# Output matmuls of two scan steps formed together on alternating column tiles

## Chip, cores and metric

One Trainium2 chip, one core. The metric is the device time of one execution in microseconds (us), as the median of repeated runs.

## The reference

The program is a chain of six transformer-like blocks on 256 tokens of width 1024, in float32. The change lies in one of them, the bidirectional state-space mixer (S5) of block 1, which for each direction computes a drive, a linear recurrence and an output:

```python
bu = lax.complex(jnp.einsum('bsgp,gnp->bsgn', u, b_bar.real),
                 jnp.einsum('bsgp,gnp->bsgn', u, b_bar.imag))
a = jnp.broadcast_to(lam_bar, bu.shape)

def combine(e1, e2):
    a1, x1 = e1
    a2, x2 = e2
    return a1 * a2, a2 * x1 + x2

_, hs = lax.associative_scan(combine, (a, bu), axis=1, reverse=reverse)
c = lax.complex(c_re.astype(f32), c_im.astype(f32))
return jnp.einsum('gpn,bsgn->bsgp', c, hs).real
```

`y_fwd + y_bwd + d_skip * h` then goes through gelu and a gated linear unit. There are 64 groups of 16 channels with 64 complex states each.

## The kernel before

The scan stage goes through 32 steps `q = (kt, j)`; a step holds two groups (128 states on the partitions) for both directions and both halves of the time axis (C = 128). In each step TensorE forms the drives in PSUM, VectorE turns them by a table of cosines and sines, which ScalarE makes, and runs four real scans into `g`, GpSimd turns the result back (two multiplications into `prod`, then a subtraction and an addition into `H`), and TensorE multiplies `H` by the output tables `cT` into 32 partitions of a PSUM bank, on the column tile `32 * j`. `g` and `H` have two buffers (`q % 2`), the drives three banks. The drives of steps q+2 and q+3 are issued together, on two row tiles in turn, ahead of the output matmuls of an even q. GpSimd may write `H` of step q once the output matmuls of q-2 are done (`s_y`), and reads the tables that ScalarE may overwrite only afterwards. After the fourth step of a tile `kt`, two matmuls (`own`) add the last term and VectorE takes the tile out.

Of the kernel before, what the change touches and what calls it, by code (L numbers as in the profile page):

```python
# [774 lines left out]
NP = ST // 2  # L775
C = T // 2
# [310 lines left out]
def s5(k, t):  # L1087


    order = [(kt, j) for kt in range(KT) for j in range(4)]  # L1090
    s_bu, s_y, s_tab = k.s5_bu, k.s5_y, k.s5_tab
    s_bm, s_parts = k.s5_bm, k.s5_parts
    s_free, s_scan, s_prod, s_out = k.s5_free, k.s5_scan, k.s5_prod, k.s5_out
    kd, tab, g, prod, H = t.kd, t.tab, t.g, t.prod, t.H
# [8 lines left out]
    def cidx(kt, j, d):  # L1103
        return d * (ST // 2) + kt * 4 + j

    with stage(k) as block:

        @block.tensor
        def _(pe):
            def lag0(n):  # L1110
                pe.wait_ge(k.s5_bn_here[min(n, 2)].s, 32 if n < 2 else 64)
                for i in range(LAG0_CHUNK):
                    c = n * LAG0_CHUNK + i
                    rows = slice(32 * (c % 4), 32 * (c % 4) + 32)
                    for a in range(2):
                        mm = pe.matmul(k.ps[rows, LAG0_BANK, c // 4 * 32:c // 4 * 32 + 32], t.own_inputs(n)[a][:, i, :],
                                       t.cT[:, 0, a, c, :, :].rearrange("p a b -> p (a b)"),
                                       start=(a == 0), stop=(a == 1), tile_position=(0, 32 * (c % 4)))
                mm.then_inc(k.s5_lag0.s, 1)

            def drives(q):

                if q % 4 == 0:
                    pe.wait_ge(k.norm_out.s, b_h + q // 4 + 1)
                if q >= 2:
                    pe.wait_ge(s_free.s, q - 1)
                mm = {}
                for d in range(2):
                    for a in range(2):
                        for s in range(2):  # L1130
                            for p in (q, q + 1):
                                kt, j = order[p]
                                rows = slice(32 * j, 32 * j + 32)
                                mm[p] = pe.matmul(k.ps[:, DRIVE_BANKS[p % 3], (2 * d + a) * C:(2 * d + a + 1) * C],
                                                  t.bT[rows, int(s == d), a, d, kt, :, :].rearrange("p a b -> p (a b)"),
                                                  k.h[rows, kt, s * C:(s + 1) * C], start=(s == 0), stop=(s == 1), tile_position=(32 * j, 0))
                mm[q].then_inc(s_bu.s, 1)
                mm[q + 1].then_inc(s_bu.s, 1)

            def own(kt):  # L1140

                for s in range(2):
                    mm = pe.matmul(k.ps[:, 2 + kt % 2, s * C:(s + 1) * C], kd[:, s, kt, :], k.h[:, kt, s * C:(s + 1) * C],
                                   start=False, stop=True, skip_group_check=True)
                return mm
            for j in range(KT):
                pe.wait_ge(k.sq_done.s, b_sq + j + 1)
                mm = pe.matmul(k.ps[:, SUM_BANK, 0:T], k.ones[:, :], k.h[:, j, :], start=(j == 0), stop=(j == KT - 1))
            mm.then_inc(k.sum_done.s, 1)
            pe.wait_ge(k.s5v.s, tables_done)  # L1150
            pe.wait_ge(k.s5_masked.s, 8)
            pe.wait_ge(k.x_done.s, b_x + KT)
            for n in range(chunks):
                lag0(n)
            drives(0)
            for q, (kt, j) in enumerate(order):
                if q % 2 == 0 and q + 2 < NP:
                    drives(q + 2)
                if j == 0 and kt >= 2:
                    pe.wait_ge(s_out.s, kt - 1)  # L1160
                if q == 4:
                    pe.wait_ge(k.s5_lag0_out.s, 1)
                pe.wait_ge(s_prod.s, q + 1)
                for d in range(2):
                    near = (1 - d) * C
                    for v in range(2):
                        pe.matmul(k.ps[32 * j:32 * j + 32, 2 + kt % 2, near:near + C],  # L1167
                                  t.cT[:, 0, v, cidx(kt, j, d), :, :].rearrange("p a b -> p (a b)"), H[:, q % 2, v, d * C:(d + 1) * C],
                                  start=(d == 0 and v == 0), stop=False, tile_position=(0, 32 * j), skip_group_check=True)
                for d in range(2):  # L1170
                    far = d * C
                    for v in range(2):
                        mm = pe.matmul(k.ps[32 * j:32 * j + 32, 2 + kt % 2, far + 1 - d:far + C - d],
                                       t.cT[:, 1, v, cidx(kt, j, d), :, :].rearrange("p a b -> p (a b)"),
                                       H[:, q % 2, v, d * C + d:(d + 1) * C - 1 + d], start=False, stop=False,
                                       tile_position=(0, 32 * j), skip_group_check=True)
                if j == 3:
                    if kt == 0:
                        pe.wait_ge(k.s5_lag0_out.s, 1)
                    mm = own(kt)  # L1180
                mm.then_inc(s_y.s, 1)

        @block.scalar
        def _(act):
# [2737 lines left out]
```

## Time and profile before

| | before |
|---|---|
| device time, median of 3 runs | 2483.07 us (2482.04 to 2484.55) |
| the profiled execution, its own time | 2482.38 us |
| its span, first to last instruction | 2480.6 us |
| mean granted TensorE clock over the span | 0.962 |
| first output matmul of the scan stage starts | 288.2 us |
| last output matmul of the scan stage starts | 427.3 us |
| 310 to 330 us: busy PE, DVE, ACT, POOL | 15.44, 19.66, 12.19, 17.90 us; clock 0.88 |
| 330 to 350 us | 18.09, 16.98, 10.83, 17.20 us; clock 0.78 |
| 350 to 370 us | 17.04, 15.96, 10.78, 16.49 us; clock 0.74 |
| 370 to 390 us | 15.09, 18.48, 12.49, 18.32 us; clock 0.91 |
| POOL in 288 to 430 us waits for DVE's scans (L1266) | 5.3 us in 6 waits |
| POOL in 288 to 430 us, wait put down to PE L1173 | 4.6 us in 2 waits |
| DVE in 288 to 430 us waits for drives (PE L1134) | 11.2 us in 6 waits |

PE is TensorE's matmuls, DVE is VectorE, ACT is ScalarE, POOL is GpSimd. The clock is given as a share of full speed: 1.0 is 2.4 GHz, 0.5 is 1.2 GHz. An fp32 matmul stands in the trace as two records, so the eight output matmuls of one step are 16 records, those of L1167 (near half) and L1173 (far half). Matmuls overlap, so one record is longer than the distance to the next. Names in the rows: `s_parts` holds `prod` and `H`, `s_cT` the output tables.

### The profile page before, as it was taken

To read this page: it belongs to the slowest core of one execution; us is meant where nothing else is said; L and a number is where in the kernel's file an instruction comes from. 1 tells how busy PE (TensorE), PEld (TensorE's weight loads), DVE (VectorE), ACT (ScalarE), POOL (GpSimd) and SP (SyncE) were. 2 spreads that over 40 slices of the span, in tenths; PEclk is the share of its full clock that TensorE was granted. 3 is DMA by queue.
4 is the path that set the end of the run, shared out by engine and by line. 5 is a ranking of instruction groups with operands and counts; after the bars stand their busy time and mean duration, and the time that the engine had idled before them with its cause. 6 is when DMAs were issued, how large, how long until landed. Compare 5 with 4: busy or idle time off the path is not lost.

```text
span 2480.6 us, 52063 instructions
## 1 busy us (share of the span) xinstructions
PE 2309.6 (93%) x20530; PEld 2218.5 (89%) x20530; DVE 1563.7 (63%) x2768; ACT 1186.7 (48%) x1956; POOL 780.3 (31%) x682
## 2 busy tenths in 40 slices
PE   7899787999999998899999999899997899999998
PEld 6899776999978988899999999789997898988997
DVE  3779787566631776666566666847667665536665
ACT  4544654544444665544444356544444445534333
POOL 1211588100068554300000037750003565554000
PEclk9999888999999999999999999999998999988999
DMA  4575200455536453455345554335552222223552
GB/s 172 202 200 179 95 1 1 136 195 183 173 125 193 142 140 114 137 186 177 128 162 183 181 164 147 123 99 188 184 186 75 74 78 88 76 86 118 181 192 85
DMA packets 103604, 344.30 MB, mean 139 GB/s; under 512 B 16400, under 2 KB 22064, under 8 KB 102912
## 3 DMA queue, kind: packets, MB, share of 16 engines
q1 hardware_dynamic: 102560, 339.61, 42.2%
q0 software_dynamic: 864, 2.16, 0.4%
q8 instruction: 129, 2.11, 0.4%
q14 instruction: 51, 0.42, 0.1%
HBM read 340.56 MB, written 1.16 MB: 138 GB/s over the span
## 4 chain that ended last, share of the span: by engine, by line
PE 69%; DVE 8%; ACT 4%; issue 2%; SPq 0%; POOL 0%; DMA 0%; DVEq 0%; ACTq 0%; POOLq 0%
PE ps L164 20%; PE ps L165 19%; PE ps L166 19%; ACT hi L102 1%; PE ps L289 1%; PE ps L1571 1%; DVE dr_aq L3338 1%; PE ps L3025 1%; DVE h_low L328 1%; PE ps L2976 1%; PE ps L1581 1%; DVE reciprocal_root L356 0%; PE ps L3018 0%; DVE lo L124 0%; PE ps L1594 0%
## 5 line engine op out<-in xcount | busy, mean ns | idle before, releaser
L164 PE MATMUL ps<-h_high,hi 128*128 128x256 f32 x3384 | 994.5, 294 | 47.1 <-DVE h_low L328 28.5
L165 PE MATMUL ps<-h_low,hi 128*128 128x256 f32 x3384 | 970.6, 287 | 0.0
L166 PE MATMUL ps<-h_high,lo 128*128 128x256 f32 x3384 | 970.2, 287 | 0.0
L102 ACT ACTIVATE hi<-raw 128x1024 fp32r<-128x1024 f32 x623 | 647.8, 1052 | 372.7 <-PE ps L166 371.8
L164 PEld LDWEIGHTS ps<-h_high,hi 128*128 128x128 f32 x3384 | 662.4, 196 | 65.6 <-DVE h_low L328 33.5
L165 PEld LDWEIGHTS ps<-h_low,hi 128*128 128x128 f32 x3384 | 663.2, 196 | 0.7
L166 PEld LDWEIGHTS ps<-h_high,lo 128*128 128x128 f32 x3384 | 662.3, 196 | 0.0
L124 DVE TENSOR_TENSOR lo<-raw,hi 128x1024 fp32r<-128x1024 f32 x422 | 509.7, 1224 | 214.4 <-ACT hi L102 213.9
L141 POOL TENSOR_TENSOR lo<-raw,hi 128x512 fp32r<-128x512 f32 x384 | 495.5, 1316 | 284.0 <-ACT hi L102 283.4
L164 PE MATMUL ps<-hidden_high,hi 128*128 128x256 f32 x1088 | 307.0, 282 | 5.0 <-DVE lo L124 3.3
L165 PE MATMUL ps<-hidden_low,hi 128*128 128x256 f32 x1088 | 308.6, 284 | 0.0
L166 PE MATMUL ps<-hidden_high,lo 128*128 128x256 f32 x1088 | 308.1, 283 | 0.0
L515 ACT ACTIVATE h<-h 128x256 f32<-128x256 f32 x132 | 55.1, 418 | 382.4 <-DVE h L532 382.4
L124 POOL TENSOR_TENSOR lo<-raw,hi 128x1024 fp32r<-128x1024 f32 x9 | 21.5, 2400 | 628.5 <-ACT hi L102 623.7
L164 PEld LDWEIGHTS ps<-hidden_high,hi 128*128 128x128 f32 x1088 | 207.7, 191 | 6.5 <-issue 4.4
L165 PEld LDWEIGHTS ps<-hidden_low,hi 128*128 128x128 f32 x1088 | 205.1, 189 | 0.0
L166 PEld LDWEIGHTS ps<-hidden_high,lo 128*128 128x128 f32 x1088 | 205.1, 188 | 0.0
L313 POOL TENSOR_TENSOR h<-h 128x256 f32<-128x256 f32 x36 | 27.6, 766 | 338.2 <-ACT h L278 335.4
L532 DVE TENSOR_TENSOR h<-ps,reciprocal_root 128x256 f32<-128x256 f32 x132 | 56.0, 424 | 111.7 <-PE ps L166 107.3
L1283 POOL TENSOR_TENSOR s_parts<-s_g,s_cw 128x512 f32<-128x512 f32 x64 | 80.7, 1283 | 19.8 <-DVE s_g L1266 11.9
L538 DVE TENSOR_TENSOR hidden_high<-h 128x256 fp32r<-128x256 f32 x132 | 57.0, 432 | 30.6 <-ACT h L515 30.6
L1167 PE MATMUL ps<-s_parts,s_cT 128*32 128x128 f32 x256 | 41.0, 313 | 31.2 <-POOL s_parts L1289 31.2
(470 smaller groups left out, 3278.2 us busy)
## 6 DMA issues: line engine op xcount, KB each, us to landing
raw<-in_weights SPq DMA_DIRECT2D x623, 512.0 KB, 3.5
at_bias<-bias_group SPq DMA_DIRECT2D x64, 64.0 KB, 2.8
consts<-in_consts SPq DMA_DIRECT2D x1, 1506.5 KB, 8.4
x<-in_x SPq DMA_DIRECT2D x1, 1024.0 KB, 4.8
s_cT<-in_s_b SPq DMA_DIRECT2D x1, 1024.0 KB, 7.5
s_cw<-in_s_c SPq DMA_DIRECT2D x1, 1024.0 KB, 9.5
s_parts<-in_s_bn SPq DMA_DIRECT2D x4, 256.0 KB, 9.3
s_cT<-s_rows POOLq DMA_DIRECT2D x16, 64.0 KB, 9.6
```

The lines of the kernel that those rows point to most:

```text
L102: act.activation(k.hi[:, item % CUT, :], k.raw[:, item % RAW, :], ACT.Copy).then_inc(k.item_rounded, 1)
L124: engine.tensor_tensor(k.lo[:, item % CUT, :], k.raw[:, item % RAW, :], k.hi[:, item % CUT, :].bitcast(F32), ALU.subtract)\
L141: ins = pool.tensor_tensor(k.lo[:, item % CUT, at], k.raw[:, item % RAW, at], k.hi[:, item % CUT, at].bitcast(F32), ALU.subtract)
L164: pe.matmul(out, wh, xh, start=start, stop=False, **more)
L165: pe.matmul(out, wh, xl, start=False, stop=False, **more)
L166: return pe.matmul(out, wl, xh, start=False, stop=stop, **more)
L313: pool.tensor_tensor(k.h[:, 0, :], k.h[:, 0, :], k.h[:, j, :], ALU.add).then_inc(k.sq_added.s, 1)
L515: act.activation(silu[:, b % 2, :], gate[:, b % 2, :], ACT.Silu).then_inc(k.silu_done.s, 1)
L532: dve.tensor_tensor(gate[:, b % 2, :], k.ps[:, gates[b % 2], 0:T], k.rs[:, 0, :], ALU.mult).then_inc(k.gate_done.s, 1)
L538: dve.tensor_tensor(hid_h[:, b % 2, :], silu[:, b % 2, :], up[:, b % 2, :], ALU.mult)
L1167: pe.matmul(k.ps[32 * j:32 * j + 32, 2 + kt % 2, near:near + C], t.cT[:, 0, v, cidx(kt, j, d), :, :].rearrange("p a b -> p (a b)"), H[:, q ...
L1283: ins = pool.tensor_tensor(prod[:, a, :, :], spread(g[:, s, a:a + 1, :], 1, 2), tab[:, q % 3, :, :], ALU.mult)
```

## The change

Where each step had its own wait for `H` and its own eight output matmuls, the steps are now taken in pairs (q, q+1). TensorE waits until `H` of both is written, then issues the 16 matmuls in the same order within a step, with the two steps in turn: q on column tile `32 * first_j`, q+1 on the next one. Both are signalled (`s_y`) at the end of the pair. The drives, `own`, buffers and the other engines are as before.

```diff
-            for q, (kt, j) in enumerate(order):
-                if q % 2 == 0 and q + 2 < NP:
+            for q in range(0, NP, 2):
+                kt, first_j = order[q]
+                if q + 2 < NP:
                     drives(q + 2)
-                if j == 0 and kt >= 2:
+                if first_j == 0 and kt >= 2:
                     pe.wait_ge(s_out.s, kt - 1)
                 if q == 4:
                     pe.wait_ge(k.s5_lag0_out.s, 1)
-                pe.wait_ge(s_prod.s, q + 1)
+                pe.wait_ge(s_prod.s, q + 2)
+                mm = {}
                 for d in range(2):
                     near = (1 - d) * C
                     for v in range(2):
-                        pe.matmul(k.ps[32 * j:32 * j + 32, 2 + kt % 2, near:near + C],
-                                  t.cT[:, 0, v, cidx(kt, j, d), :, :].rearrange("p a b -> p (a b)"), H[:, q % 2, v, d * C:(d + 1) * C],
-                                  start=(d == 0 and v == 0), stop=False, tile_position=(0, 32 * j), skip_group_check=True)
+                        for s, j in enumerate((first_j, first_j + 1)):
+                            pe.matmul(k.ps[32 * j:32 * j + 32, 2 + kt % 2, near:near + C],
+                                      t.cT[:, 0, v, cidx(kt, j, d), :, :].rearrange("p a b -> p (a b)"), H[:, s, v, d * C:(d + 1) * C],
+                                      start=(d == 0 and v == 0), stop=False, tile_position=(0, 32 * j), skip_group_check=True)
                 for d in range(2):
                     far = d * C
                     for v in range(2):
-                        mm = pe.matmul(k.ps[32 * j:32 * j + 32, 2 + kt % 2, far + 1 - d:far + C - d],
-                                       t.cT[:, 1, v, cidx(kt, j, d), :, :].rearrange("p a b -> p (a b)"),
-                                       H[:, q % 2, v, d * C + d:(d + 1) * C - 1 + d], start=False, stop=False,
-                                       tile_position=(0, 32 * j), skip_group_check=True)
-                if j == 3:
+                        for s, j in enumerate((first_j, first_j + 1)):
+                            mm[s] = pe.matmul(k.ps[32 * j:32 * j + 32, 2 + kt % 2, far + 1 - d:far + C - d],
+                                              t.cT[:, 1, v, cidx(kt, j, d), :, :].rearrange("p a b -> p (a b)"),
+                                              H[:, s, v, d * C + d:(d + 1) * C - 1 + d], start=False, stop=False,
+                                              tile_position=(0, 32 * j), skip_group_check=True)
+                mm[0].then_inc(s_y.s, 1)
+                if first_j == 2:
                     if kt == 0:
                         pe.wait_ge(k.s5_lag0_out.s, 1)
-                    mm = own(kt)
-                mm.then_inc(s_y.s, 1)
+                    mm[1] = own(kt)
+                mm[1].then_inc(s_y.s, 1)
```

## Rows read from the trace of the kernel before

**Rows 1.** Timeline, GpSimd, one step: start us, length us, engine, line, operation.
```profile
378.76 2.51 POOL L1283 TENSOR_TENSOR s_parts<-s_g,s_cw 128x512 f32<-128x512 f32 x2
...
381.35 0.72 POOL L1288 TENSOR_TENSOR s_parts<-s_parts 128x256 f32<-128x256 f32 x1
...
382.03 0.72 POOL L1289 TENSOR_TENSOR s_parts<-s_parts 128x256 f32<-128x256 f32 x1
...
382.89 2.50 POOL L1283 TENSOR_TENSOR s_parts<-s_g,s_cw 128x512 f32<-128x512 f32 x2
```

**Rows 2.** Timeline, TensorE, output matmuls at the end of the stage.
```profile
419.10 1.87 PE L1173 MATMUL ps<-s_parts,s_cT 128*32 128x127 f32 x8
...
421.50 1.06 PE L1167 MATMUL ps<-s_parts,s_cT 128*32 128x128 f32 x8 [0.53 <-POOL s_parts L1289]
...
422.40 1.03 PE L1173 MATMUL ps<-s_parts,s_cT 128*32 128x127 f32 x8
```

**Rows 3.** Timeline, TensorE, small matmuls that go round four column tiles.
```profile
272.23 1.39 PE L1116 MATMUL ps<-s_cT,s_parts 128*32 128x32 f32 x122
```

## The prediction

> GpSimd sets the pace of the scan stage. One step of it takes 4.13 us, from 378.76 to 382.89, with hardly a gap [rows 1], and 32 such steps make 132 of the stage's 139 us. VectorE is close behind, and TensorE waits in every step. So time taken off TensorE is off the path; what counts is when it hands `H` back and when the drives start.
>
> The output matmuls of a step take 1.93 us, 421.50 to 423.43, the last one's drain included [rows 2]. Small matmuls over four column tiles leave every 11 ns for 32 columns [rows 3], against some 107 ns for 128 columns, or 27 ns for 32, on a single tile [rows 2]. Column tiles therefore do overlap, and I expect a pair of steps in about 2.0 us instead of 3.6. The drives behind it start as late as before, within 0.1 us.
>
> New is that step q's matmuls wait for `H` of q+1, and GpSimd wants to overwrite `H` of q 2.73 us after that: written at 382.75, next subtraction 2.59 us behind 382.89 [rows 1]. A pair of 2.0 us fits, without a wait. At half clock the far half alone takes 1.87 us instead of 1.03 [rows 2], so a pair takes about 3.7 us and GpSimd waits about 1 us. The stage's mean clock of 0.74 to 0.91 puts roughly a third of the time at half, say 5 of 16 pairs: up to 5 us, of which I count 2, since the drop seldom covers a whole pair. The end of the stage comes 0.1 us later. Sum: 0 from the saved matmul time, +2 us in waits.
>
> The strongest way to a clearly slower time is that the two tiles do not overlap: then a pair takes 3.6 us, `H` comes 0.9 us late and the drives 1.7 us late in each of 16 pairs, and the time is about 2503 us. A faster time would need earlier drives, and nothing here starts them earlier.
>
> I predict 2485 us, between 2480.5 and 2493, with a chance of 0.07 for faster, 0.70 for within 0.2%, and 0.23 for slower.

## The result, and the profile after

| | before | changed |
|---|---|---|
| device time, median of 19 runs each | 2478.04 us | 2496.21 us |
| ratio, 95% interval | | 1.0069 (1.0059 to 1.0078) |
| span of the profiled execution | 2480.6 us | 2495.0 us |
| end of the last `own` matmul of the scan stage | 428.17 us | 446.21 us |
| from there to the end of the span | 2052.4 us | 2048.8 us |
| GpSimd's first instruction of the scan stage starts | 284.15 us | 285.61 us |
| the stage, from there to the end of that `own` matmul | 144.0 us | 160.6 us |
| granted clock, 288 to 428 us | 0.85 | 0.61 |

The kernel became slower by 0.7%. The loss lies in the scan stage. It ends 18.0 us later, of which 1.5 us had come about before the stage began, and 16.6 us within it. What comes behind the stage took 3.6 us less in this execution. The parts before and behind the stage differ by a few us from one profiled execution to the next, so the stage is compared by its own length:

```profile
284.15 2.49 POOL L1283 TENSOR_TENSOR s_parts<-s_g,s_cw 128x512 f32<-128x512 f32 x2 [6.60 <-DVE s_g L1266]
...
285.61 2.49 POOL L1288 TENSOR_TENSOR s_parts<-s_g,s_cw 128x512 f32<-128x512 f32 x2 [7.54 <-DVE s_g L1271]
```

The first of these rows is of the kernel before, the second of the changed kernel.

The changed kernel by stretches of the stage, with the columns busy time and count of PE, PEld, DVE, ACT and POOL, then the granted clock, the DMA share and GB/s. Line L1170 is now the near half, L1177 the far half, L1288 to L1294 are GpSimd's.

```profile
310.00:330.00 20.00, 13.50 (x132) 11.82 (x132) 16.38 (x38) 9.91 (x29) 15.39 (x16) 0.59 0.01 2
330.00:350.00 20.00, 13.53 (x132) 11.78 (x132) 16.37 (x38) 9.90 (x29) 15.40 (x17) 0.59 0.00 1
350.00:370.00 20.00, 13.55 (x132) 11.78 (x132) 16.38 (x38) 9.95 (x28) 15.41 (x17) 0.59 0.01 2
370.00:390.00 20.00, 13.59 (x132) 11.78 (x132) 16.37 (x38) 9.97 (x28) 15.51 (x16) 0.59 0.00 1
```

GpSimd, which had 16.5 to 18.3 us of work in 20, has 15.4. VectorE has 16.4, where it had 16.0 to 19.7. TensorE has 13.5 us instead of 15 to 18, and its clock stays at 0.59.

Waits of the changed kernel between 288 and 445 us (waiter, what it waited for, us in total, times, the longest):

```profile
PE ps L1170 <- POOL s_parts L1294: 57.1, 16, 7.0
...
DVE normed_result L1253 <- PE ps L1134: 25.2, 9, 4.1
POOL s_parts L1288 <- DVE s_g L1271: 20.7, 14, 2.8
...
POOL s_parts L1293 <- PE ps L1177: 5.2, 8, 1.2
```

The profile before puts 5.3 us of GpSimd's waiting down to VectorE's scans and 4.6 us to output matmuls, the latter at L1283, the start of a step. At L1283 GpSimd waits for scans and its own step before, not for output matmuls, and the rows show that the scans came last (338.02 in the kernel before, with the scan ending at 337.54 + 0.40 = 337.94):

```profile
337.54 0.40 DVE L1266 TENSOR_TENSOR_SCAN s_g<-s_w,ps 128x128 f32<-128x128 f32 x1
...
338.02 2.50 POOL L1283 TENSOR_TENSOR s_parts<-s_g,s_cw 128x512 f32<-128x512 f32 x2 [1.98 <-PE ps L1173]
```

So GpSimd waited 9.9 us for scans before and waits 20.7 us for them now, 10.8 us more. The 5.2 us for `H` to be handed back are wholly new and come from the joint signals. Together that is 16.0 us more, nearly the 16.6 us by which the stage grew. VectorE in turn waits 25.2 us for the drives, where it was 11.2.

TensorE alone, on the changed kernel's timeline, over one round of four steps (start us, length us, engine, line, operation, idle time before it and what ended that):

```profile
336.40 2.05 PE L1134 MATMUL ps<-h,s_bT 32*128 32x128 f32 x32
343.97 1.92 PE L1170 MATMUL ps<-s_parts,s_cT 128*32 128x128 f32 x16 [5.52 <-POOL s_parts L1294]
345.68 1.91 PE L1177 MATMUL ps<-s_parts,s_cT 128*32 128x127 f32 x16
347.51 1.22 PE L1143 MATMUL ps<-h,s_cw 128*128 128x128 f32 x4
348.67 3.79 PE L1134 MATMUL ps<-h,s_bT 32*128 32x128 f32 x32
353.42 1.92 PE L1170 MATMUL ps<-s_parts,s_cT 128*32 128x128 f32 x16 [0.97 <-POOL s_parts L1294]
355.10 1.83 PE L1177 MATMUL ps<-s_parts,s_cT 128*32 128x127 f32 x16
356.86 2.05 PE L1134 MATMUL ps<-h,s_bT 32*128 32x128 f32 x32
364.39 1.92 PE L1170 MATMUL ps<-s_parts,s_cT 128*32 128x128 f32 x16 [5.48 <-POOL s_parts L1294]
```

And the granted clock in the same round, TensorE alone (window, its length, busy time and count of PE, then the clock, the DMA share and GB/s):

```profile
336.40:338.40 2.00, 2.00 (x34) 1.00 0.00 0
338.50:343.90 5.40, 0.00 (x0) 0.60 0.00 0
344.00:347.40 3.40, 3.40 (x32) 0.50 0.00 0
348.70:352.20 3.50, 3.50 (x33) 0.50 0.02 5
```

The round is read so. TensorE finishes drives at full clock at 338.45 and waits 5.52 us for the `H` of two steps; in that time the clock falls to half. Outputs, `own` and drives then run at half clock and end at 352.46, which is 8.5 us after the pair could start. VectorE has by then waited 3.77 us for its drives:

```profile
352.48 0.69 DVE L1253 TENSOR_TENSOR normed_result<-ps,s_cw 128x512 f32<-128x512 f32 x1 [3.77 <-PE ps L1134]
...
356.04 1.27 POOL L1288 TENSOR_TENSOR s_parts<-s_g,s_cw 128x512 f32<-128x512 f32 x1 [2.77 <-DVE s_g L1271]
```

GpSimd waits 2.77 us for the scans behind them. The next pair still runs at half clock, the clock comes back for the drives behind it (2.05 us), and then the long wait returns. So the round repeats: the pair behind the long wait starts at 323.55, 343.97, 364.39, 384.81 and 405.24 us, every 20.4 us for four steps, where GpSimd's own pace [rows 1] is 4 x 4.13 = 16.5 us.

The column tiles do overlap. Sixteen records leave in 345.68 - 343.97 = 1.71 us at half clock. The kernel before needed as long for eight at half clock:

```profile
334.35 1.92 PE L1167 MATMUL ps<-s_parts,s_cT 128*32 128x128 f32 x8
...
336.06 1.27 PE L1173 MATMUL ps<-s_parts,s_cT 128*32 128x127 f32 x5
```

The Trainium skill, page "TensorE: Matmul & The Clock Gate", section "Measured speedup vs the span model", has 2.38x for three column tiles of 512 columns. The trace agrees that column tiles overlap: here two tiles of 128 columns, in fp32, do in 1.71 us twice the records that one tile does in 1.71 us.

### The profile page after: what moved, and what is told of

It reads as the page before. It is cut to its first block, busy times and chain, and to the rows that moved or that the text cites. A ratio compares the mean times of both kernels' runs of the same rounds, so it can differ in the third digit from the quotient of the medians.

```text
span 2495.0 us, 52063 instructions
## 1 busy us (share of the span) xinstructions
PE 2296.1 (92%) x20530; PEld 2207.6 (88%) x20530; DVE 1563.0 (63%) x2768; ACT 1188.1 (48%) x1956; POOL 784.0 (31%) x682
## 4 chain that ended last, share of the span: by engine, by line
PE 69%; DVE 7%; ACT 4%; issue 2%; POOL 0%; DMA 0%; SPq 0%; DVEq 0%; ACTq 0%; POOLq 0%
PE ps L164 20%; PE ps L165 19%; PE ps L166 19%; ACT hi L102 1%; PE ps L289 1%; PE ps L1576 1%; DVE dr_aq L3343 1%; PE ps L3030 1%; DVE h_low L328 1%; PE ps L2981 1%; PE ps L1586 0%; DVE reciprocal_root L356 0%; PE ps L3023 0%; PE ps L1599 0%; DVE lo L124 0%
## 5 line engine op out<-in xcount | busy, mean ns | idle before, releaser
L1288 POOL TENSOR_TENSOR s_parts<-s_g,s_cw 128x512 f32<-128x512 f32 x64 | 81.0, 1288 | 30.7 <-DVE s_g L1271 28.2
L1170 PE MATMUL ps<-s_parts,s_cT 128*32 128x128 f32 x256 | 30.4, 416 | 57.1 <-POOL s_parts L1294 57.1
L1170 PEld LDWEIGHTS ps<-s_parts,s_cT 128*32 128x32 f32 x256 | 21.7, 165 | 62.6 <-POOL s_parts L1294 48.7
```

Source lines behind the costliest of these rows:

```text
L1288: ins = pool.tensor_tensor(prod[:, a, :, :], spread(g[:, s, a:a + 1, :], 1, 2), tab[:, q % 3, :, :], ALU.mult)
```

## Experiments

The theory: the joint wait leaves TensorE idle in one long stretch and with less to do, the granted clock falls to half, and outputs and drives at half clock reach GpSimd and VectorE too late. The rivals: the joint wait and late signals cost by themselves; the wait for `H` to be handed back is the cost; alternating column tiles is the cost. The four kernels are compared with a second set of 19 runs of the kernel before (2478.16 us). The first and the third have 10 runs each, the second and the fourth 4.

### The changed kernel with filler matmuls where the first step's outputs used to run

```diff
+                pe.wait_ge(s_prod.s, q + 1)
+                for d in range(2):
+                    for which in range(2):
+                        for v in range(2):
+                            at = T + which * C
+                            pe.matmul(k.ps[32 * first_j:32 * first_j + 32, 2 + kt % 2, at:at + C],
+                                      t.cT[:, which, v, cidx(kt, first_j, d), :, :].rearrange("p a b -> p (a b)"),
+                                      H[:, 0, v, d * C:(d + 1) * C],
...
                 pe.wait_ge(s_prod.s, q + 2)
```

Expected: 

> The changed kernel, with eight extra matmuls of the shape of one step's output matmuls, on the first step's H and tables, into columns of PSUM that nothing reads, put where the kernel before ran the output matmuls of the first step: once H of q is there and before the wait for H of q+1. They add work (about 1.9 us per pair at full clock) and change no dependency. Theory A (the joint wait leaves TensorE idle for 3 to 7 us ahead of each pair, the granted clock falls to half, and pair and drives at half clock come too late for GpSimd and VectorE): the mean clock of the scan stage rises from about 0.59 to 0.8 or more, the stage ends near 428 us instead of 444, and the kernel takes 2475 to 2487 us, though it does more work. Theory B (the joint wait and the late signals cost by themselves, whatever the clock): 2495 us or more, as the pair starts no earlier.

Measured: 2480.29 us, ratio 1.0015 (0.9999 to 1.0032). The clock between 288 and 428 us was 0.90. The stage began at 284.38 and ended at 429.04 us, so it was 144.7 us long, against 144.0 before and 160.6 in the changed kernel. VectorE waited 11.5 us for drives, and GpSimd 7.4 us for scans and 3.2 us for `H` to be handed back. A round of it, TensorE alone, the filler at L1169:

```profile
379.71 1.93 PE L1169 MATMUL ps<-s_parts,s_cT 128*32 128x128 f32 x16
382.90 1.07 PE L1180 MATMUL ps<-s_parts,s_cT 128*32 128x128 f32 x16 [1.25 <-POOL s_parts L1304]
383.79 1.04 PE L1187 MATMUL ps<-s_parts,s_cT 128*32 128x127 f32 x16
384.76 2.05 PE L1134 MATMUL ps<-h,s_bT 32*128 32x128 f32 x32
387.42 1.93 PE L1169 MATMUL ps<-s_parts,s_cT 128*32 128x128 f32 x16 [0.60 <-POOL s_parts L1304]
391.73 1.07 PE L1180 MATMUL ps<-s_parts,s_cT 128*32 128x128 f32 x16 [2.38 <-POOL s_parts L1304]
...
394.23 2.05 PE L1134 MATMUL ps<-h,s_bT 32*128 32x128 f32 x32
```

The 128 extra matmuls, eight for each of 16 pairs, took the loss from 0.69% to 0.15%, with an interval that includes zero. The joint wait, the joint signals and the alternating tiles are all still in this kernel. At full clock a pair takes 383.79 + 1.04 - 382.90 = 1.93 us, and pair and drives are done 3.9 us after the pair could start, or 4.6 us where `own` stands between them (391.73 to 396.28). GpSimd's waits for scans and for `H` are 10.6 us together, against 9.9 before and 25.9 in the changed kernel, so late drives and late handback both go with the low clock. The result is the one that the clock theory gives, and it speaks against all three rivals as the main cause.

### The joint wait kept, the two column tiles one after the other

```diff
                 pe.wait_ge(s_prod.s, q + 2)
-                mm = {}
...
+                for s, j in enumerate((first_j, first_j + 1)):
+                    for d in range(2):
+                        near = (1 - d) * C
+                        for v in range(2):
+                            pe.matmul(k.ps[32 * j:32 * j + 32, 2 + kt % 2, near:near + C],
...
+                    if j == 3:
...
+                        mm = own(kt)
+                    mm.then_inc(s_y.s, 1)
```

Expected: 

> The changed kernel with the joint wait for H of both steps kept, but the eight matmuls of q on its column tile first and those of q+1 behind, each step signalled at its own end, so no two column tiles alternate. TensorE is then busy about 1.7 us longer per pair at full clock and idle that much shorter. Theory A: if the shorter idle time keeps the clock mostly at full, the mean clock is 0.75 or more and the time 2478 to 2490 us, below the changed kernel though the pair takes twice as long; if the clock still falls to half, a pair takes 6.9 us and the time is 2510 us or more. The trace tells which by the clock. Theory B (the joint wait costs by itself): about 2496 us with a clock like before. A third theory, that alternating column tiles itself costs: about 2480 us at any clock.

Measured: 2503.49 us, ratio 1.01 (1.0077 to 1.0122), the clock 0.76 between 288 and 428 us. TensorE alone, one round:

```profile
341.70 1.91 PE L1169 MATMUL ps<-s_parts,s_cT 128*32 128x128 f32 x8 [5.92 <-POOL s_parts L1291]
...
347.60 0.71 PE L1143 MATMUL ps<-h,s_cw 128*128 128x128 f32 x4
348.24 2.05 PE L1134 MATMUL ps<-h,s_bT 32*128 32x128 f32 x32
351.13 1.03 PE L1169 MATMUL ps<-s_parts,s_cT 128*32 128x128 f32 x8 [0.84 <-POOL s_parts L1291]
...
354.30 2.05 PE L1134 MATMUL ps<-h,s_bT 32*128 32x128 f32 x32
362.23 1.91 PE L1169 MATMUL ps<-s_parts,s_cT 128*32 128x128 f32 x8 [5.87 <-POOL s_parts L1291]
```

The clock came out as expected, the time did not: no theory had named 2503 us at that clock. The mistake in the expectation was to think that a mostly full clock is enough. What counts is when pair and drives are done, from the moment `H` of both is there. Here that is 8.6 us (341.70 to 350.29, with `own` between) and 5.2 us (351.13 to 356.35) in turn, through a long pair, and in the changed kernel 8.5 and 5.5 us (353.42 to 358.91), through a slow clock. Both rounds last about 20.5 us, and the stage here 166.5 us. The theory that alternating tiles cost falls, since without them the kernel is slower. With the joint wait in place the overlap is needed, as a pair of 3.2 us at full clock (351.13 to 354.30) is late as well. How much of the 25 us is still clock, as every other pair begins at half clock, this run does not tell apart. It does show what a long idle stretch does by itself: each step has as many output matmuls on one tile as in the kernel before, yet every pair behind a wait of 5.9 us begins at half clock, and the clock of the stage is 0.76 against 0.85. The stage is longer too, so the same work is spread over more time.

### The kernel before without the far half of the outputs

```diff
-                        pe.matmul(k.ps[32 * j:32 * j + 32, 2 + kt % 2, near:near + C],
+                        mm = pe.matmul(k.ps[32 * j:32 * j + 32, 2 + kt % 2, near:near + C],
...
-                for d in range(2):
-                    far = d * C
-                    for v in range(2):
-                        mm = pe.matmul(k.ps[32 * j:32 * j + 32, 2 + kt % 2, far + 1 - d:far + C - d],
...
```

Expected: 

> The kernel before, with the four far-half output matmuls of every step left out (part of the output sum is not computed), per-step waits kept. Less work for TensorE and no later signal, so by every theory but A it takes as long as before or less. Theory A: less activity on TensorE lets the clock fall; mean clock in the stage 0.55 to 0.75 instead of 0.84, the drives take 3.8 us instead of 2.05 in most pairs, and the kernel gets slower than before by 3 to 15 us.

Measured: 2484.61 us, ratio 1.0022 (1.0007 to 1.0037), the clock 0.60 between 288 and 428 us. TensorE alone:

```profile
394.22 1.91 PE L1167 MATMUL ps<-s_parts,s_cT 128*32 128x128 f32 x8 [2.40 <-POOL s_parts L1282]
396.07 1.22 PE L1143 MATMUL ps<-h,s_cw 128*128 128x128 f32 x4
397.22 3.79 PE L1134 MATMUL ps<-h,s_bT 32*128 32x128 f32 x32
400.94 1.92 PE L1167 MATMUL ps<-s_parts,s_cT 128*32 128x128 f32 x8
403.20 1.91 PE L1167 MATMUL ps<-s_parts,s_cT 128*32 128x128 f32 x8 [0.35 <-POOL s_parts L1282]
405.04 3.79 PE L1134 MATMUL ps<-h,s_bT 32*128 32x128 f32 x32
```

GpSimd's waits between 288 and 450 us, and its first instruction of the stage:

```profile
POOL s_parts L1276 <- DVE s_g L1259: 18.5, 11, 7.2
...
286.91 2.48 POOL L1276 TENSOR_TENSOR s_parts<-s_g,s_cw 128x512 f32<-128x512 f32 x2 [7.21 <-DVE s_g L1259]
```

With 128 of the 256 output matmuls gone, and nothing waited for that was not waited for before, the clock falls as low as in the changed kernel, and most drives take 3.79 us. So less work by itself brings the clock down. It costs little time here. The wait of 7.2 us stands ahead of GpSimd's first instruction and belongs to no step. The others are 11.3 us, against 9.9 in the kernel before. The stage runs from 286.91 to 432.63 us, which is 145.7 us, 1.7 us more than before. It began 2.8 us later than in the kernel before, and no edited line had run by then, so the 0.22% cannot all be put down to the clock.

A likely reason for the small loss is that an output of four matmuls is short even at half clock, and that it waits for the `H` of one step only. No run has the low clock with per-step waits and all of the output matmuls.

### The changed kernel with four buffers of H

```diff
-        self.prod, self.H = self.parts[:, 0, :, :, :], self.parts[:, 1, :, :, :]
+        self.prod = self.parts[:, 0, :, :, :]
+        self.H = [self.parts[:, 1, 0, :, :], self.parts[:, 1, 1, :, :]] + [part[:, :, :] for part in self.k.hid]
...
-                if q >= 2:
-                    pool.wait_ge(s_y.s, q - 1)
+                if q >= 4:
+                    pool.wait_ge(s_y.s, q - 3)
...
```

Expected: 

> The changed kernel with four buffers of H instead of two (the two new ones in FFN buffers that are free in this stage, whose type rounds the states of half of the steps), so that GpSimd waits for the output matmuls of q-4 instead of q-2. This takes away the wait for the handback of H, the only cost that the prediction priced, and leaves the late drives. In the changed kernel's trace that wait is 5.2 us in all, and VectorE's waits for the drives are 25.2 us against 11.2 before. If the late drives are the main cost: 2490 to 2496 us, with GpSimd's wait for scans still about 20 us. If the handback is the main cost: 2476 to 2484 us.

Measured: 2495.21 us, ratio 1.0063 (1.0038 to 1.0087), against 1.0069 of the changed kernel. Its waits in the stage, and GpSimd's first instruction:

```profile
POOL s_parts L1289 <- DVE s_g L1272: 26.7, 14, 7.8
...
DVE normed_result L1254 <- PE ps L1135: 18.6, 7, 3.8
...
287.51 2.49 POOL L1289 TENSOR_TENSOR s_parts<-s_g,s_cw 128x512 f32<-128x512 f32 x2 [7.80 <-DVE s_g L1272]
```

The clock is 0.65. No wait of GpSimd for output matmuls is left. Of the 26.7 us for scans, 7.8 us stand ahead of its first instruction; the other 18.9 us are 9.0 more than before, against 10.8 more in the changed kernel. The stage runs from 287.51 to 442.40 us, which is 154.9 us: 5.7 us less than in the changed kernel, about the 5.2 us of the handback, and 10.9 us more than in the kernel before. So about a third of the stage's loss is the handback, and the rest, the late drives, stays.

The time of the kernel hardly shows it. The median is 1.0 us below the changed kernel's, from four runs. In the profiled execution, which was the slowest of the four, the stage began 1.9 us later than in the changed kernel, and the part behind it took 2054.5 us against 2048.8. Whether that is variation between executions or an effect of the borrowed buffers is open.

## Why the prediction was wrong

The prediction was 2485 us, within 2480.5 to 2493, and most likely no change. The kernel took 2496.2 us against 2478.0, 0.7% longer. The forecast stood on the first three runs of the kernel before, 2483.1 us, where the median of 19 is 2478.0. So it meant 2 us more than before and at most 10, and the change cost 18.

The main cause of the loss is the granted clock of TensorE in the scan stage, which fell from 0.85 to 0.61 of full speed. The output matmuls of two steps (a pair) now wait for one moment and are over sooner, so TensorE is idle for some 5.5 us ahead of every other pair and has less work. At half clock (1.2 GHz) the pair, the two `own` matmuls and the drives behind them ended 8.5 us after the pair could start, where at full clock it is 4.6 us. VectorE waited 25.2 us for drives instead of 11.2, GpSimd 20.7 us for VectorE's scans instead of 9.9, and 5.2 us for `H` to be handed back instead of none. The stage took 160.6 us instead of 144.0.

It is shown by giving TensorE work back. With eight filler matmuls per pair, in the place where the first step's outputs used to run, and with the joint wait and the alternating tiles kept, the clock was 0.90, the stage took 144.7 us, and the kernel 2480.3 us, 1.0015 (0.9999 to 1.0032) of the kernel before. So the joint wait costs next to nothing when the clock stays mostly at full. The opposite cut shows that less work brings the clock down: the kernel before, with half of its output matmuls left out and its waits as they were, had a clock of 0.60. Its stage took 145.7 us, and the kernel 1.0022 (1.0007 to 1.0037) of the kernel before. So the low clock was cheap there too, with outputs half as long. The loss of 16.6 us came where the low clock met the joint wait, with the outputs of two steps and then the drives in one row.

Point by point:

- That GpSimd sets the pace, at 4.13 us per step, and that time taken off TensorE is off the path, was right. With the clock brought back by filler, a pair took 1.93 us, as long as one step's outputs before, and the stage was 0.6 us longer and not shorter.
- That TensorE waits in every step was a misreading. In the kernel before it waits ahead of 24 of the 32 outputs. At the other eight `H` was there already and TensorE was the late one.
- That two column tiles overlap fully was right: at full clock a pair takes 1.93 us where 2.0 was expected, and at half clock 16 records leave in 1.71 us, as 8 did on one tile.
- For tiles that do not overlap the prediction had 2503 us, and the kernel with the joint wait kept and the tiles one after the other took 2503.5 us. That agreement is luck. The forecast was 20 us above 2483.1 and the result is 25 us above 2478.2, a pair at full clock took 3.2 us and not 3.6, and the clock, 0.76 in that run, has a part that the forecast did not count.
- The step that failed was the clock. The prediction took the stage's clock as it was, 0.74 to 0.91, and said that 5 of 16 pairs would be at half. But the change itself moves the clock, since it takes work from TensorE and collects its idle time. After it, 15 of 16 pairs ran their whole near half at half clock. The profile before had the signs: a clock of 0.85 in this stage against 0.962 over the span, and output matmuls that ran at half after idle times of 2.1 us, as in this row:

```profile
417.39 1.92 PE L1167 MATMUL ps<-s_parts,s_cT 128*32 128x128 f32 x8 [2.13 <-POOL s_parts L1289]
```

- The price of half clock was put at 2 us, all of it for the late handback of `H`. That term was too small: one wait was forecast at about 1 us and measured 0.65 us on average, at most 1.2, but there were eight of them, 5.2 us in all. With four buffers of `H` it was gone, and the stage was 5.7 us shorter, 154.9 us.
- The larger term was put at nothing: GpSimd's added wait for scans, 10.8 us. It comes from the drives, which stand behind the pair in TensorE's order, so a slow pair and slow drives (3.79 us instead of 2.05) add up before VectorE can start. "Drives start as late as before, within 0.1 us" holds at equal clock only. With four buffers of `H` this part stayed, and the kernel took 2495.2 us.

The Trainium skill, page "TensorE: Matmul & The Clock Gate", section "HAM oscillation — how this bites in real kernels", describes such a rhythm for waits on DMA: a short burst of matmuls, then a wait for its next input, and every burst starts at the low clock. The trace agrees, with GpSimd's `H` as the input: the clock was 0.50 in the pair behind the 5.5 us wait and 1.00 in the drives ahead of it.

What stays open is how the fall of the clock to 0.61 divides between the longer idle stretches and the smaller amount of work. Each lowers it by itself. With half of the outputs left out it was 0.60, and TensorE's longest idle time in the stage was 3.4 us. With the joint wait and the tiles one after the other, so that at equal clock each step's outputs took as long on one tile as before, it was 0.76, with idle times of 5.9 us. It is open too what the low clock would cost with a wait per step and all of the outputs.

## What to carry to other kernels

When a change makes TensorE's work shorter in a stage where it already waits, ask what that does to its clock, and price everything that stands behind it in its queue at half clock, not the changed matmuls alone. Batching two steps behind one wait turns several short idle times into one long one. Where another engine paces the stage, as GpSimd does here, the shorter batch brings nothing, and with the lower clock it cost 16.6 us here.

## What the runs showed of the hardware

- Extra matmuls whose result nobody reads took the changed kernel from 2496.2 to 2480.3 us.
- Leaving out half of the output matmuls of a stage took TensorE's clock there from 0.85 to 0.60. The stage became no shorter for it: 145.7 us against 144.0, and the kernel took 1.0022 (1.0007 to 1.0037) of the time before.
- With the joint wait and alternating tiles the stage took 16.6 us more than before at a clock of 0.61, and 0.6 us more at a clock of 0.90.
- A rhythm of work and clock can hold itself: in the changed kernel, rounds of 20.4 us with one pair and its drives wholly at half clock, one pair almost wholly at half and its drives at full, repeated four times within 0.01 us.
